# VectorE takes the low parts of h at the changes of chunk, and the end of FFN1 runs without GpSimd

**Profiler page.** One profiled execution on the slowest core, in us unless ns is written; L12 is line 12 of the kernel. 1 busy time (PEld: TensorE's weight loads), 2 busy tenths in 40 slices (PEclk: granted clock), 3 DMA queues, 4 the chain that ended last, 5 costly groups with the idle time before them and its releaser, 6 DMA issues. The chain is left out here.

```text
span 1024.1 us, 13098 instructions; the slowest of 8 cores (1011.2 to 1024.1 us)
## 1 busy us (share of the span) xinstructions
PE 970.4 (95%) x4998; PEld 828.1 (81%) x4998; DVE 757.5 (74%) x1035; ACT 440.1 (43%) x620; POOL 156.3 (15%) x94
## 2 busy tenths in 40 slices
PE   5999999999999999988998998998999978999997
PEld 4888888888888888866876886875889878999996
DVE  3879776876876777779669768887705786899876
ACT  3844334334334334354134324363314445555763
POOL 0000000000000000045004003142002553554002
PEclk7999999999999999998999999999999978999998
DMA  8304225322322332395255225134013447787880
GB/s 204 125 1 154 113 83 195 114 93 103 114 105 92 114 111 85 114 286 236 83 162 209 73 84 194 54 105 146 22 42 103 113 158 197 250 262 247 282 279 22
DMA packets 39950, 141.52 MB, mean 138 GB/s; under 512 B 4880, under 2 KB 7888, under 8 KB 34512
## 3 DMA queue, kind: packets, MB, share of 16 engines
q1 hardware_dynamic: 39744, 140.66, 41.6%
q10 hardware_dynamic: 144, 0.03, 0.0%
HBM read 119.64 MB, written 21.03 MB: 137 GB/s over the span
## 5 line engine op out<-in xcount | busy, mean ns | idle before, releaser
L2086 PE MATMUL ps<-op_hi,wr_hi 128*128 128x512 f32 x840 | 330.5, 394 | 16.7 <-DVE x L1514 14.8
L2086 PE MATMUL ps<-op_lo,wr_hi 128*128 128x512 f32 x840 | 329.2, 392 | 0.0
L2086 PE MATMUL ps<-op_hi,wr_lo 128*128 128x512 f32 x840 | 329.1, 392 | 0.0
L2086 PEld LDWEIGHTS ps<-op_hi,wr_hi 128*128 128x128 f32 x840 | 159.1, 189 | 53.9 <-DVE x L1514 18.6
L2086 PEld LDWEIGHTS ps<-op_hi,wr_lo 128*128 128x128 f32 x840 | 159.0, 189 | 33.5
L2086 PEld LDWEIGHTS ps<-op_lo,wr_hi 128*128 128x128 f32 x840 | 159.2, 190 | 33.0
L925 ACT ACTIVATE wr_hi<-wr_raw 128x512 fp32r<-128x512 f32 (+1 forms) x124 | 75.7, 618 | 175.7 <-DVE wr_raw L1364 74.1
L814 POOL TENSOR_TENSOR op_lo<-op_raw,op_hi 128x1024 fp32r<-128x1024 f32 (+1 forms) x12 | 33.4, 2807 | 584.6 <-ACT op_hi L942 584.6
L2184 PE MATMUL ps<-xhl,wh 128*128 128x268 f32 (+2 forms) x336 | 90.6, 358 | 8.5 <-DVE xhl L1939 3.9
L1355 DVE TENSOR_TENSOR wr_lo<-wr_raw,wr_hi 128x512 fp32r<-128x512 f32 (+1 forms) x124 | 85.7, 713 | 11.0 <-ACT wr_hi L925 6.1
L1514 DVE SCALAR_TENSOR_TENSOR x<-ps,x 128x512 f32<-128x512 f32 x84 | 57.6, 686 | 37.5 <-PE ps L2086 37.3
(11 more groups left out here) (286 smaller groups left out, 1572.7 us busy)
## 6 DMA issues: line engine op xcount, KB each, us to landing
wst<-w_units SPq DMA_DIRECT2D x100, 512.0 KB, 4.6
h_ops<-hq SPq DMA_DIRECT2D x11, 1792.0 KB, 6.6
op_raw<-h_ops SPq DMA_DIRECT2D x14, 1024.0 KB, 11.2
wpair<-w_up SPq DMA_DIRECT2D x11, 1024.0 KB, 4.9
wpair<-w_gate SPq DMA_DIRECT2D x10, 1024.0 KB, 9.0
wpair<-w_down SPq DMA_DIRECT2D x8, 1024.0 KB, 7.7
op_raw<-h_ops SPq DMA_DIRECT2D x7, 768.0 KB, 7.2
x<-x_slots SPq DMA_DIRECT2D x2, 2048.0 KB, 10.1
```

The lines of the kernel that those rows point to most:

```text
L2086: last = pe.matmul(out, w_[idx][:, m, :], x_[:, n, :], start=idx in (0, 1, 3) and m == 0 and w_ is wr_hi and x_ is xh_, stop=m == npair - ...
```

**Starting point.**

| | before |
|---|---|
| median of 3 runs | 1020.41 us (1019.95 to 1021.93) |
| the profiled execution | 1025.85 us, span of its slowest core 1024.1 us |
| spans of the eight cores | 1011.2 to 1024.1 us |
| PE busy | 970.4 us, 95% of the span |
| DVE busy | 757.5 us, 74% |
| ACT busy | 440.1 us, 43% |
| POOL busy | 156.3 us, 15% |

**Reference program.**

```python
x = x + 0.5 * swiglu(rms_norm(x, n_f1), wg1, wu1, wd1)   # (silu(x @ wg) * (x @ wu)) @ wd
h = rms_norm(x, n_mix) @ w_in                            # D_MODEL 1024, D_FF 2816
...                                                      # three mixers, W_o, FFN2, embedding, norm
```

**Modification.** At the changes of chunk VectorE makes all seven low parts of h, and low parts of weights for products 2, 4, 5 and 6 of the new chunk's first unit move behind the change. The last sums of h go from GpSimd to VectorE, into the first down unit. The additions of squares and the copy to `x_own` go from GpSimd to VectorE and ScalarE. The loads of h are issued in one run. The matmuls of the means move behind the second K tile of the first K unit.

```diff
+    def lo_at(u, idx):
+        if u >= UP_UNITS and (u - UP_UNITS) % NQ < 2:
+            return HI_AT[idx]
+        return LO_AT[idx]
...
             load_down(0)
-            load_h(0, 0, 3)
+            load_h(0)
             load_down(1)
-            load_h(0, 3, NPROD)
             load_down(2)
             store_h(PAIRS - 1)
 
             sp.wait_ge(hop_out, 16 * PAIRS)
-            sp.dma_start(x[:, KT // 2:KT, :], a["x_slots"][:, KT // 2:KT, :]).then_inc(reloaded, 16)
+            for b in range(2):
+                tiles = slice(KT // 2 + 2 * b, KT // 2 + 2 * b + 2)
+                sp.dma_start(x[:, tiles, :], a["x_slots"][:, tiles, :]).then_inc(reloaded[b], 16)
             for w in range(3, DOWN_UNITS):
-                change = w % NQ == 1 and w > NQ
-                if change:
-                    load_h(w // NQ, 0, 3)
+                if w % NQ == 1 and w > NQ:
+                    load_h(w // NQ)
                 load_down(w)
-                if change:
-                    load_h(w // NQ, 3, NPROD)
...
-            def last_h():
...
-            for c in range(len(CHUNKS)):
-                for n in H_POOL:
-                    if c == 0 and n == H_POOL[1]:
-                        last_h()
-                    pool.wait_ge(hop_hi, NPROD * c + n + 1)
-                    for piece in range(2):
-                        low, cols_ = h_lo_columns(c, piece)
-                        pool.tensor_tensor(x_op_lo(n)[:, low], x_op_raw(n)[:, low], x_op_hi(n)[:, cols_].bitcast(F32),
-                                           ALU.subtract).then_inc(hop_lo_pool, 1)
-
-            for j in range(1, KT):
-                pool.wait_ge(sq_set, j + 1)
-                if j > 1:
-                    pool.wait_ge(sq_added, j - 1)
-                pool.tensor_tensor(acc1[:], acc1[:], sq1[j % 2][:], ALU.add).then_inc(sq_added, 1)
...
-            pool.wait_ge(dve_rd, drained(UNITS - 1, NPROD))
-            pool.wait_ge(r_full, 1)
-            pool.tensor_copy(x_own[:, :, own], x[:, :, own]).then_inc(own_set, 1)
...
+                if first_of_chunk(u):
+                    h_part_hi(u, 3)
+                    w_op_hi(u, 4)
+                    h_part_hi(u, 4)
+                    w_op_hi(u, 5)
+                    w_op_hi(u, 6)
+                    h_part_hi(u, 5)
+                    h_part_hi(u, 6)
+                for idx in (0, 1, 3, 2) if last_of_chunk(u) else (0, 1, 3, 2, 4, 5, 6):
                     if w < DOWN_UNITS - 1:
                         w_op_hi(u + 1, idx)
-                    if last_of_chunk(u) and idx == 6:
-                        h_part_hi(u + 1, 3)
-                        h_part_hi(u + 1, 4)
+                    if last_of_chunk(u) and idx > 0:
+                        h_part_hi(u + 1, {1: 0, 3: 1, 2: 2}[idx])
...
                         elif idx == 5:
                             act.wait_ge(dve_rd, drained(u, 6))
                             x_hi(KT - 2)
-                            square(KT - 2)
-                            split_hi(U_K[1])
                         elif idx == 6:
                             act.wait_ge(dve_rd, drained(u, 7))
                             x_hi(KT - 1)
+                            square(KT - 2)
                             square(KT - 1)
+                            split_hi(U_K[1])
+                            act.activation(x_own[:, :, own], x[:, :, own], ACT.Copy).then_inc(own_set, 1)
...
                 add_product(u, 2)
+                add_product(u, 3)
+                w_sum(u + 1, 1)
                 h_part_lo(u + 1, 0)
+                add_product(u, 4)
+                w_sum(u + 1, 2)
+                h_part_lo(u + 1, 1)
+                w_op_lo(u + 1, 3)
+                w_sum(u + 1, 3)
+                h_part_lo(u + 1, 2)
+                add_product(u, 5)
+                add_product(u, 6)
+                w_sum(u + 1, 4)
...
+            def down_after_change(u):
+                k = PAIRS - 1
+                first = u == UP_UNITS
+                add_product(u, 0)
+                w_op_lo(u, 2)
+                h_part_lo(u, 3)
+                w_op_lo(u, 4)
+                add_product(u, 1)
+                h_part_lo(u, 4)
+                add_product(u, 2)
+                w_op_lo(u, 5)
+                h_part_lo(u, 5)
                 add_product(u, 3)
+                w_op_lo(u, 6)
+                h_part_lo(u, 6)
+                add_product(u, 4)
+                if first:
+                    h_product(u - 1, k, 2, 5, 2)
+                    h_product(u - 1, k, 3, 3, 1)
+                w_op_lo(u + 1, 0)
+                w_op_lo(u + 1, 1)
+                if first:
+                    h_sums(k)
+                    h_last_sum(u - 1, k)
+                add_product(u, 5)
+                w_sum(u + 1, 1)
+                w_sum(u + 1, 2)
+                add_product(u, 6)
+                add_product(u + 1, 0)
+                w_op_lo(u + 1, 3)
+                w_sum(u + 1, 3)
+                w_sum(u + 1, 4)
+                w_op_lo(u + 1, 2)
+                w_op_lo(u + 1, 4)
+                add_product(u + 1, 1)
+                w_op_lo(u + 1, 5)
+                add_product(u + 1, 2)
+                w_op_lo(u + 1, 6)
...
+            def down_second(u):
+                add_product(u, 3)
+                w_op_lo(u + 1, 0)
+                w_op_lo(u + 1, 1)
                 w_sum(u + 1, 1)
                 w_sum(u + 1, 2)
                 w_op_lo(u + 1, 3)
...
                 add_product(u, 5)
                 w_sum(u + 1, 4)
                 w_op_lo(u + 1, 2)
+                if u == UNITS - 3:
+                    late_square_added(1)
...
+            def late_square_added(j):
+                dve.wait_ge(sq_set, j + 1)
+                if j > 1:
+                    dve.wait_ge(sq_added, j - 1)
+                dve.tensor_tensor(acc1[:], acc1[:], sq1[j % 2][:], ALU.add).then_inc(sq_added, 1)
+            def down_last(u):
+                late_square_added(4)
+                late_square_added(5)
+                add_product(u, 1)
+                add_product(u, 2)
+                x_lo(0)
+                x_lo(1)
+                add_product(u, 3)
+                x_lo(2)
+                add_product(u, 4)
+                x_lo(3)
+                split_lo(U_GL)
+                add_product(u, 5)
+                x_lo(4)
+                add_product(u, 6)
+                for j in range(5, KT):
+                    x_lo(j)
+                split_lo(U_K[0])
+                late_square_added(6)
+                late_square_added(7)
...
-            for n in U_V[:2]:
-                split_lo(n)
...
+                        pe.wait_ge(hop_lo, NPROD * chunks_before(u) + idx + 1)
+                    product(u, idx)
...
-            pe.wait_ge(sq_added, KT - 1)
-            slot_means(acc1)
 
             def k_unit(c):
                 n = U_K[c]
                 unit_ready(pe, n)
                 for k in range(KT):
+                    if c == 0 and k == 2:
+                        pe.wait_ge(sq_added, KT - 1)
+                        slot_means(acc1)
```

More of the change, by code:

```diff
@@ L395, in hybrid_trunk @@
         hop_lo = sem("hop_lo")
-        hop_lo_pool = sem("hop_lo_pool")
-        reloaded = sem("reloaded")
+        reloaded = [sem(f"reloaded{b}") for b in range(2)]
         reloaded_low = sem("reloaded_low")
@@ L555, in first_of_chunk, with h_lo_columns @@
             return u >= UP_UNITS and (u - UP_UNITS) % NQ == 0
[L557 to L564, removed]
+        def h_lo_columns(c):
             p0, p1 = CHUNKS[c]
-            cut = (p1 - p0 + 1) // 2
-            first, last = ((0, p1 - p0), (0, cut), (cut, p1 - p0))[0 if piece is None else piece + 1]
-            return slice(KP - (p1 - p0) + first, KP - (p1 - p0) + last), slice(first, last)
+            return slice(KP - (p1 - p0), KP), slice(0, p1 - p0)
         def chunks_before(u):
@@ L685, in load_down, with load_h @@
                              ).then_inc(wp_landed[u % 2], 16)
-            def load_h(c, n0, n1):
+            def load_h(c):
                 p0, p1 = CHUNKS[c]
@@ L690, in load_h @@
                 sp.wait_ge(hop_out, 16 * p1)
-                for n in range(n0, n1):
+                for n in range(NPROD):
                     sp.wait_ge(prod, made(u, n))
@@ L826, in pool_lo @@
                                    ).then_inc(w_lo_pool, 1)
-            pool.wait_ge(dve_rd, drained(UNITS - 1, NPROD))
-            pool.wait_ge(r_full, 1)
-            pool.tensor_copy(x_own[:, :, own], x[:, :, own]).then_inc(own_set, 1)
             pool.wait_ge(mix_in, MIX_IN)
+            pool.wait_ge(reset_set, 2)
             pool.wait_ge(own_set, 1)
@@ L982, in up @@
                 w_op_hi(u + 1, 2)
-                w_op_hi(u + 1, 4)
                 if last:
                     h_part_hi(u + 1, 2)
+                    return
+                w_op_hi(u + 1, 4)
                 w_op_hi(u + 1, 5)
                 w_op_hi(u + 1, 6)
-                if last:
```

(59 more changed lines are left out.)

**Predicted.** TensorE was taken to bound the kernel, with matmuls back to back except where VectorE is late. The terms 6.3 + 6.5 + 1 - 1 gave about 13 us gained: 1007.5 us, range 1002 to 1015.

**Effect.** Run time went down by 1.2%.

The changed kernel takes 1009.23 us, the median of its runs, against 1020.41 us. The ratio is 0.9879, with a 95% interval of 0.986 to 0.9898: 1.2% or some 11 us faster.

The account below looks back on a forecast made before the run.

Parts of the forecast that it names:

- The mechanism: VectorE and GpSimd seem to share a way to memory, so GpSimd's work beside VectorE is not free.
- The end: At the end of FFN1, about three x_lo's remain, 3.8 us instead of 9.9; the K unit gains 6 to 6.5 us.
- the means only move: In the first K unit, the means only move behind two K tiles; the last additions of squares should be done by then.
- The changes of chunk: At the three changes of chunk, TensorE's idle time was to fall by some 6 to 7 us.
- Half of the idle time goes: Half of TensorE's idle 14 us at the changes of chunk was expected to go, some 6 to 7 us.
- Least at the first change: The gain was expected smallest at the first change of chunk, where VectorE also gets six h operations.
- the six h operations of 0.6 us: VectorE's extra operations on 512 columns at the first change, 0.6 us each, 3.6 us in the slower case.
- Largely paid by the contention: VectorE's two added low parts of h a change, 5 us, are largely paid by the contention that goes.
- The danger I named: VectorE falls behind by 5 us at every change, plus 3.6 us at the first: about 1027 us; chance of slower 0.07.
- The order: At the changes, the new order puts off weight parts needed later, helping pay for VectorE's added work; no separate size.
- The clock: The granted clock of 0.91 behind the gaps at the changes may give back 1 us.
- the later streaming of weights: Perhaps 1 us is lost where weights are streamed later.

**Why the prediction was right, and where it was not.**

The main cause of the 11.2 us is that GpSimd no longer works beside VectorE while TensorE depends on VectorE. The number that shows it: with GpSimd additions that nothing in the stage uses put back at the changes of chunk alone, the kernel took 1022.6 us on cores 0 to 3, against 1006.8 us for the changed kernel and 1017.4 us for the kernel before on the same chip. Put back at the end of FFN1 alone, such additions brought it to 1012.9 us. That GpSimd's results came late was a small part: in the kernel before, TensorE waited for them 0.7 to 2.1 us on seven of eight cores, and for VectorE 11 to 15 us on each.

- **The mechanism was right.** I argued that the two engines share a way to memory, from an x_lo that took 1.27 us alone and four that took 9.90 us beside GpSimd. The traces make it sharper: of VectorE's operations those with two SBUF inputs were held up (0.69 us became 2.0 to 2.9), and the 84 additions that read PSUM were not (676 to 694 ns before, 680 to 693 after, on core 2). The page "SBUF — State Buffer" of the Trainium skill says, under "Who interferes with whom", that VectorE and GpSimd have a shared port pair under an exclusive lock, that a VectorE instruction with two SBUF inputs contends with a GpSimd instruction that reads SBUF, and that one with at most one SBUF input, outside VectorE's two-port modes, does not. This case's traces agree: for the last two with the numbers just given, for the lock in that a held operation ended about 0.55 us after GpSimd's instruction.
- **The end, 6 to 6.5 us forecast, gave 5.0.** The forget gate's unit shortened from 12.85 to 7.15 us, 5.7 us, near the 6 forecast. The K unit began 7.2 us behind the last down product, and 14.5 us before; the means, which had stood between, now come inside it. But from the gate's unit's start to the first V product only 5.0 us were won (42.15 to 37.1), for I added up VectorE's time and left out TensorE's clock. With the clock at 1.00 throughout, this stretch took 34.8 us (core 1 with the old order and all low parts on VectorE); in the changed kernel it took 36.3 us on four cores, where the granted clock was 0.95, and 38.0 us on the other four, at 0.91. So behind the gate's unit it took 29.3 us before and 29.2 after on the four cores at 0.95, but 30.8 on the other four. That the means only move was right. In the kernel before, TensorE had no wait at the means; in the changed kernel, put back ahead of the K unit, they cost about 1.5 us, 1.29 us of it a wait for the last squares, which VectorE now adds late. The move won nothing by itself, and it kept that new wait off the path.
- **The changes of chunk, 6 to 7 us forecast, gave 5.0 us of idle time, and the whole stage of the gate, up and down units 5.6 us.** "Half of the idle time goes" was a guess with no row behind it. It came out a little high: in the stage, from the fourth gate or up unit's first product to the last down product, TensorE's waits fell from 13.4 to 7.7 us, and the rows I took it from were those of the slowest core, whose 16.7 us were 3 us above the median of the eight.
- **"Least at the first change" was the wrong step.** I expected the smallest gain there, and it gave the largest: TensorE's idle time at the first change fell from 6.8 to 3.1 us, at the second change from 3.0 to 1.9, at the third only from 2.0 to 1.8. I counted the six h operations of 0.6 us that VectorE gets there as a cost. What I left out is that on GpSimd these six took 13 us (450.6 to 464.0 us on core 2), in which VectorE's operations stretched. The six seem to cost something: in the changed kernel the longest wait of the stage, 2.35 us, stands behind them, for a weight's low part of the second down unit. No run takes them out.
- **"Largely paid by the contention" was too timid.** I reckoned that the 5 us of added VectorE work a change are mostly won back. With the low parts of products 1 and 5 given back to GpSimd in the otherwise changed kernel, and VectorE so relieved of 4.6 us at each of the first two changes, TensorE's waits in the stage rose from 7.7 to 17.6 us and the kernel took 1017.0 us. At the first change VectorE's operations stretched by 7.4 us to spare it 4.6. So the added work was paid in full and more. The danger I named, that VectorE falls behind at every change (1027 us), did not come: it was busy 23.9 of 25 us at the first change, and TensorE idled 1.0 us there (core 2).
- **The order hardly counts.** I named it, without a price, beside the contention as what pays for the added work. With the old order and all low parts on VectorE the kernel took 1007.8 us, the stage as long as in the changed kernel (585.6 and 585.8 us). With GpSimd out of the way the order is worth 0 to 1 us.
- **Two small terms did not show.** The clock was to give back 1 us at the gaps. It did rise: on core 3 the granted clock went from 0.95 to 0.97 in the 64 us around the first change and from 0.98 to 1.00 in the 85 us behind that. Yet the stage became shorter by 5.6 us and its waits by 5.7, so something else took that share back; no run isolates it. The 1 us to be lost in the later streaming of weights was not there: from the first V product to the end it took 296.2 us before and 296.25 after.
- **The total was in part luck.** The sum came to 1007.5 us against 1009.23 measured. The main terms were each about 1 us too high, the two small ones cancelled, and the gain at the changes lay mainly at the one where I expected least.

What stays open: why two low parts on GpSimd cost more in the new order (17.6 us of waits) than in the kernel before (13.4 us), where GpSimd had the last sums too. It may depend on where each stretched operation falls between TensorE's needs; no run isolates that.

**What to carry to other kernels.**

Here GpSimd's work left alone only those operations of VectorE that read an input from PSUM. Where VectorE's work has two inputs in SBUF, compare what GpSimd's instructions take, not what VectorE saves, and look in the timeline for equal operations of unequal length. To price such contention, put work that nobody needs on the other engine, on a buffer of its own: it splits "it is in the way" from "its result is late" in one run. A stage's idle time is best read on all cores, since the slowest core's rows can overstate it (16.7 against 13.4 us here).

**What the hardware showed that I had not expected.**

- The hold lasts about as long as the other engine's instruction. With two low parts on GpSimd, an operation of 0.69 us that met a GpSimd instruction ended about 0.55 us after that instruction's end, once 2.88 us after its own start. GpSimd is held too: two additions of 1.89 us each took 5.70 us beside three x_lo's of VectorE. Which engine is held depends on the meeting: with idle additions at the changes, a GpSimd addition that began at 546.70 us (core 3), while VectorE was in a low part of h, took 2.69 us in place of 1.89, and VectorE's next operation with two SBUF inputs, at 546.96 us, took its usual 0.68.
- Behind the end of FFN1 TensorE's clock falls from its upper level (2.4 GHz) to the lower one (1.2 GHz) for a while although TensorE is busy throughout. The windows view of the changed kernel, core 2, and of the kernel with the old order and all low parts on VectorE, core 1 (the clock is the third number from the end):

```profile
685.00:695.00 10.00, 10.00 (x41) 7.42 (x40) 7.30 (x6) 5.97 (x6) 0.63 (x1) 1.00 0.48 150
695.00:705.00 10.00, 10.00 (x26) 6.38 (x25) 6.34 (x8) 6.83 (x7) 0.00 (x0) 0.66 0.25 100
```

```profile
685.00:695.00 10.00, 10.00 (x37) 6.41 (x36) 4.72 (x5) 5.71 (x6) 0.00 (x0) 1.00 0.57 206
695.00:705.00 10.00, 10.00 (x46) 8.29 (x45) 9.86 (x13) 3.78 (x6) 0.00 (x0) 1.00 0.00 0
```

Core 2 did 26 matmuls in the 10 us at 0.66 where the other did 46, though the two windows do not hold quite the same work. The stretch from the gate's unit's start to the first V product is the same 140 matmuls on both: the one took 38.0 us, at a granted clock of 0.91, the other 34.8 us at 1.00. No run here shows what decides it.
